# Rebuilding the borders of a seven-product MLP in an eight-core encoder kernel

## The chip, the cores and the metric

The kernel runs on the eight cores of one Trainium2 chip. Each core takes one sequence of the batch (2048 tokens, 1024 channels) through the whole network; the cores exchange nothing. The metric is the device time in microseconds (us) of the slowest core, as the median of several executions.

## The reference, cut to what matters

```python
def sq_relu_mlp(h, w_up, w_down):
    a = jax.nn.relu(h @ w_up)
    return (a * a) @ w_down
...
for i in range(2):
    h = rms_norm(x, norm_mix[i])
    x = x + (dilated_attention_mixer(h, ...) if i == 0 else short_conv_mixer(h, ...))
    x = x + sq_relu_mlp(rms_norm(x, norm_mlp[i]), *mlp_params[i])
return rms_norm(x, final_norm)
```

Layer 0 mixes tokens by attention, layer 1 by a gated convolution of width 3. Each layer ends in an MLP of 1024 to 4096 to 1024 channels. Input and output are float32; the kernel multiplies in bfloat16 and sums in float32.

## The kernel before

**Layout.** Everything lies transposed: channels on the 128 partitions, tokens along the free axis. The residual stream x is eight chunks of 128 channels by four tiles of 512 tokens (`xs(tt, c, ...)`, tt 0 to 3), in float32. The normalised stream h is the bfloat16 buffer `hT`. All buffers are offsets in one arena, and two buffers at the same offsets wait for each other.

**Order.** The program is a list of operations with the ranges that they read and write. A planner (`Prog.schedule`) gives each a start by assumed costs (`c_act`, `c_dve`, fixed formulas for GpSimd) and a priority `p.pri` (the lower goes first); for some operations it also picks the engine from a list of alternatives, whichever engine is free first. The result is one fixed in-order stream for each engine with semaphore waits. Where the real times differ from the assumed ones, an engine waits at its next instruction even if a later one is ready. The costs are those of all stages, attention too.

**The MLP.** Both matrix products go by blocks of two by two with seven block products in place of eight (Strassen's scheme in Winograd's form). `quad` is one such product: weights blocks A11, A12, A21, A22 and their sums S1 to S4; the operand's four blocks (two channel halves by two token tiles, 2q and 2q+1) and their sums T2, T3, T4. Seven products of four matmuls of 128x512 make 28 matmuls and fill four PSUM banks; there are eight banks, so two quads run interleaved. Token pair q=0 is tiles 0 and 1, q=1 is tiles 2 and 3. Inside a quad ScalarE (ACT) copies two partial results, VectorE (DVE) adds twice (line 371: once from SBUF and PSUM into the bank `bc`, once into the SBUF buffer `p5`), and the quad's last products wait for these.

- `Weights` loads one 128x2048 block set by a DMA that GpSimd (POOL) issues, into a ring of three buffers `Ws`, and makes four sums of 128x512 on DVE or POOL (line 1062). S1 overwrites A21. The two S-buffers `We` turn about.
- `h_sums(q)` makes T2, T3, T4 of a token pair from h: eight DVE instructions of 128x1024 (line 1036), in place over the second block. `up_evac` applies ReLU (ACT) and squares (line 1155 POOL or 1156 ACT), and `sums` makes the activations' block sums in four DVE instructions of 128x512 (line 1013). `down_evac` adds results to x.
- `mlp` runs four passes `pr` of a quarter of the 4096 hidden channels: in each, four `up` weight sets m=0..3 and four `down` sets, each with q=0 and q=1 together. In the last pass the down products of q=0 go by quads, and tiles 2 and 3 go plainly, 64 matmuls of 128x512 a tile, so that their norms can start tile by tile. For the plain part the four weight sets are loaded a second time, without sums. `tail` starts the norm of a tile.

**Norms.** `norm_tile` squares eight chunks, sums over channels, takes Ln and Exp on ACT, and scales with eight DVE instructions (line 374). The sum goes in one of two ways: `on_pe`, eight matmuls with a matrix of ones; or `square_sum`, seven float32 adds on POOL in a chain (line 371) and one matmul. Before, only each mixer's tile 3 (norms 1 and 3) and the two last half tiles go `on_pe`, besides the very first norm.

**Borders.** Border 1 is from the attention's output projection to MLP 0, border 2 from MLP 0 to the convolution, border 3 from the convolution's output projection to MLP 1, and the end is MLP 1's last pass with the final norm, whose eight chunks a tile are stored by one DMA each from SP (SyncE). At borders 1 and 3 the projection of tile tt is added to x by eight DVE instructions (`add_x`, line 371), then normalised; after tiles 1 and 3 `h_sums` follows. Its priority number is 8047 or 21047, that of an up quad about 10000 or 30000.

Of the kernel before, what the change touches and what calls it, by code (L numbers as in the profile page):

```python
# [21 lines left out]
U_NB = U_SM + 192  # L22
U_RS = U_NB + 2048
U_END = 106416
A_0, A_1 = U_V + 12288, U_W + 10752
# [24 lines left out]
class Prog:  # L50
# [58 lines left out]
    def schedule(self):  # L109
# [19 lines left out]
        qfree = {"sp": 0.0, "pool": 0.0}  # L129
# [165 lines left out]
def build_nc():  # L295
# [24 lines left out]
    with ExitStack() as st:  # L320
# [19 lines left out]
        def c_dve(n, fast):  # L340
            return 0.16 + (0.00053 if fast else 0.00104) * n
# [26 lines left out]

        def TT(eng, out, in0, in1, op, R, W, n, fast=False):
            cost = c_dve(n, fast) if eng == "dve" else 0.2 + 0.0019 * n  # L370
            return p.op(eng, lambda e: e.tensor_tensor(out=out, in0=in0, in1=in1, op=op), R, W, cost)  # L371

# [28 lines left out]
        nrt = [[B(o, 1024, True), B(U_NB, 1024, True)] for o in (0, A_0 + 5120, U_V + 11264, A_0 + 5120, U_V + 11264)]  # L401
# [60 lines left out]
        nsq = [[B(lo + 1024 * i, 1024, True) for i in range(5)] for lo in (A_0, A_0, U_V + 6144, A_0, U_HT + 10240)]  # L462
# [23 lines left out]
        def sq_at(gidx, c, c0, n):  # L486
            if gidx < 4:
                return h_ap(c, c0, n), h_r(c, c0, n)
            lo = 8192 + 256 * c
# [501 lines left out]
        def norm_x(gidx, tt, lo, n, fn):  # L991
            norm_tile(gidx, lambda c: xs(tt, c, lo, n), tt * 512 + lo, n, main.next(), fn, on_pe=n < 512 or (gidx in (1, 3) and tt == 3), after=11)
# [3 lines left out]
        hE = [[B(U_V + 6144 * q + 2048 * i, 2048) for i in range(3)] for q in range(2)]  # L996
        aB = [B(o, 4096) for o in (A_1, A_1 + 7168, A_1 + 14336, A_0)]
        aE = [[B(b.off + 4096 + 1536 * q, 1536) for q in range(2)] for b in aB]
        Ws = [B(U_W + 2048 * i, 2048) for i in range(3)]
        We = [B(U_W + 6144 + 1536 * i, 1536) for i in range(2)]  # L1000
        p5 = [B(o, 1024, True) for o in (U_W + 9216, U_C + C_O1, U_RS)]
        rb_ = [B(o, 512) for o in (U_W + 10240, U_OT + 15872, U_NB + 1024, U_NB + 1536)]
        ri, wn, en, pn = [0], [0], [0], [0]

        def sums(t, b11, b12, b21, b22, n, engs, pri):

            keep, p.pri = p.pri, pri
            for (o, i0, i1, op) in ((t[2], b22, b12, ALU.subtract), (b12, b12, b11, ALU.subtract),
                                    (t[0], b22, b12, ALU.subtract), (t[1], b21, t[0], ALU.subtract)):
                alts = []  # L1010
                for e_ in engs:
                    alts.append((e_, lambda e, o=o, i0=i0, i1=i1, op=op:
                                 e.tensor_tensor(out=o[0], in0=i0[0], in1=i1[0], op=op),  # L1013
# [420 lines left out]
```

How the kernel before makes its waits and increments, by code:

```python
        def run_stream(ename, eng):  # L249
            for o in streams[ename]:
                for key, v, d in o.waits:
                    eng.wait_ge(sems[key], 16 * v if key[0] == "c" else d.sig_idx)
                inst = o.fn(eng)
                if o.chan is not None:
                    inst.then_inc(sems[("c", o.chan)], 16)
                elif o.sig:
                    inst.then_inc(sems[("e", ename)], 1)
            for c, n in count.items():
                if chan_eng[c] == ename and know[ename].get(("c", c), 0) < n:
                    eng.wait_ge(sems[("c", c)], 16 * n)
```

## Time and profile before

| | |
|---|---|
| median of three runs | 1460.48 us (1460.13 to 1461.56) |
| the profiled execution: its own time | 1458.53 us |
| its span on the slowest core (core 5), first to last instruction | 1457.0 us |
| the other cores' spans | 1450.3 to 1456.4 us |
| TensorE (PE) busy | 1375.3 us, 94% |
| DVE, ACT, POOL busy | 985.4, 706.1, 535.2 us |
| mean granted clock of TensorE | 0.970 |

Busy time is a share of the whole span; what a stage is limited by shows only in that stage. "PEclk" is the granted clock as a share of 2.4 GHz: 1.00 is 2.4 GHz and 0.50 is 1.2 GHz.

### The profile page before, as it was taken

To read this page: it belongs to the slowest core of one execution; us is meant where nothing else is said; L and a number is where in the kernel's file an instruction comes from. 1 tells how busy PE (TensorE), PEld (TensorE's weight loads), DVE (VectorE), ACT (ScalarE), POOL (GpSimd) and SP (SyncE) were. 2 spreads that over 40 slices of the span, in tenths; PEclk is the share of its full clock that TensorE was granted. 3 is DMA by queue.
4 is the path that set the end of the run, shared out by engine and by line. 5 is a ranking of instruction groups with operands and counts; after the bars stand their busy time and mean duration, and the time that the engine had idled before them with its cause. 6 is when DMAs were issued, how large, how long until landed. Compare 5 with 4: busy or idle time off the path is not lost.

```text
span 1457.0 us, 21254 instructions; the slowest of 8 cores (1450.3 to 1457.0 us)
## 1 busy us (share of the span) xinstructions
PE 1375.3 (94%) x6777; PEld 631.7 (43%) x6777; DVE 985.4 (68%) x1429; ACT 706.1 (48%) x1183; POOL 535.2 (37%) x484
## 2 busy tenths in 40 slices
PE   4999999999799999999979899999799999999975
PEld 1566444433344444444434344444244444444434
DVE  3644788567976676776668644459876676776678
ACT  3664678543471551733723333333471652734733
POOL 5200001127543443433366222244343443433382
PEclk9999999679999999999999999999999999999998
DMA  9942634800022232222261533220022222222257
GB/s 244 208 93 64 134 105 129 223 30 1 0 46 47 40 51 45 46 44 35 45 101 28 73 44 43 33 42 1 15 44 44 44 44 44 45 44 44 45 107 198
DMA packets 46333, 98.78 MB, mean 68 GB/s; under 512 B 4640, under 2 KB 25488, under 8 KB 44176
## 3 DMA queue, kind: packets, MB, share of 16 engines
q0 software_dynamic: 37696, 73.67, 28.1%
q1 hardware_dynamic: 8528, 23.75, 5.7%
q8 instruction: 57, 0.93, 0.3%
q14 instruction: 52, 0.43, 0.1%
HBM read 135.83 MB, written 8.50 MB: 99 GB/s over the span
## 4 chain that ended last, share of the span: by engine, by line
PE 82%; DVE 7%; issue 3%; POOL 3%; DMA 3%; ACT 1%; DVEq 0%; POOLq 0%; ACTq 0%
PE psum L355 82%; DVE arena L374 4%; POOL arena L371 2%; DVE arena L371 2%; DMA arena<-xT 2%; DMA arena<-wup 1%; ACT arena L366 1%; DMA arena<-bias 0%; POOL arena L387 0%; DVE arena L1013 0%; DVE psum L371 0%; ACT arena L477 0%; POOL arena L1062 0%; DVE arena L1036 0%; POOL arena L1155 0%
## 5 line engine op out<-in xcount | busy, mean ns | idle before, releaser
L355 PE MATMUL psum<-arena 128*128 128x512 bf16 (+7 forms) x6777 | 1375.3, 367 | 71.0 <-ACT arena L499 15.7
L355 PEld LDWEIGHTS psum<-arena 128*128 128x128 bf16 (+2 forms) x6777 | 631.7, 102 | 814.3 <-issue 190.5
L371 DVE TENSOR_TENSOR arena<-arena,psum 128x512 f32<-128x512 f32 (+1 forms) x452 | 305.0, 685 | 236.4 <-PE psum L355 225.3
L371 POOL TENSOR_TENSOR arena<-arena 128x512 f32<-128x512 f32 (+2 forms) x123 | 166.2, 1356 | 152.2 <-DVE arena L374 87.9
L374 DVE SCALAR_TENSOR_TENSOR arena<-arena 128x512 bf16<-128x512 f32 (+2 forms) x232 | 193.7, 883 | 17.1 <-ACT arena L366 12.3
L366 ACT ACTIVATE arena<-psum 128x512 bf16<-128x512 f32 (+1 forms) x246 | 163.9, 684 | 83.9 <-PE psum L355 83.1
L1155 POOL TENSOR_TENSOR arena<-arena 128x512 bf16<-128x512 bf16 x91 | 115.6, 1279 | 215.2 <-ACT arena L366 214.9
L381 ACT COPY psum<-psum 128x512 f32<-128x512 f32 x120 | 68.8, 576 | 224.9 <-PE psum L355 164.2
L1013 DVE TENSOR_TENSOR arena<-arena 128x512 bf16<-128x512 bf16 x224 | 142.0, 650 | 12.7 <-ACT arena L1156 2.0
L371 DVE TENSOR_TENSOR psum<-arena,psum 128x512 f32<-128x512 f32 x120 | 83.4, 695 | 84.1 <-PE psum L355 82.9
L1062 POOL TENSOR_TENSOR arena<-arena 128x512 bf16<-128x512 bf16 x95 | 121.6, 1280 | 49.9 <-DVE arena L1062 19.4
L381 ACT COPY arena<-psum 128x512 f32<-128x512 f32 x155 | 90.5, 586 | 85.7 <-PE psum L355 85.1
L371 DVE TENSOR_TENSOR arena<-arena 128x2048 bf16<-128x2048 bf16 (+4 forms) x127 | 116.6, 959 | 22.0 <-ACT arena L366 14.9
L381 ACT CAST arena<-psum 128x512 bf16<-128x512 f32 (+2 forms) x148 | 85.6, 584 | 94.3 <-PE psum L355 91.9
L366 ACT ACTIVATE arena<-arena 128x512 f32<-128x512 f32 (+2 forms) x148 | 93.8, 642 | 63.8 <-DVE arena L371 48.1
L477 ACT ACTIVATE arena<-arena 128x512 f32<-128x512 f32 x92 | 57.4, 630 | 112.0 <-DVE arena L371 74.0
L1170 POOL TENSOR_TENSOR arena<-arena 128x512 f32<-128x512 f32 x34 | 43.4, 1276 | 181.1 <-DVE arena L371 181.1
L1062 DVE TENSOR_TENSOR arena<-arena 128x512 bf16<-128x512 bf16 x161 | 98.7, 613 | 14.0 <-DMA arena<-wup 4.6
L1156 ACT ACTIVATE arena<-arena 128x512 bf16<-128x512 bf16 x165 | 102.6, 628 | 9.3 <-ACT arena L366 0.7
L383 DVE CAST arena<-psum 128x512 bf16<-128x512 f32 (+2 forms) x28 | 20.2, 720 | 54.4 <-PE psum L355 54.3
L387 POOL DMA_DIRECT2D arena<-wqk x8 | 7.5, 932 | 89.9 <-PE psum L355 89.9
L366 ACT ACTIVATE arena<-psum,arena 128x512 f32<-128x512 f32 (+1 forms) x28 | 18.8, 670 | 38.6 <-PE psum L355 38.4
(30 smaller groups left out, 206.1 us busy)
## 6 DMA issues: line engine op xcount, KB each, us to landing
arena<-wdn POOLq DMA_DIRECT2D x40, 512.0 KB, 5.4
arena<-xT POOLq DMA_DIRECT2D x16, 1024.0 KB, 9.3
arena<-wup POOLq DMA_DIRECT2D x32, 512.0 KB, 5.4
arena<-arena SPq DMA_DIRECT2D x14, 512.0 KB, 4.2
arena<-scr SPq DMA_DIRECT2D x14, 512.0 KB, 6.2
arena<-win POOLq DMA_DIRECT2D x8, 768.0 KB, 9.2
outT<-arena SPq DMA_DIRECT2D x24, 256.0 KB, 3.7
arena<-wqk POOLq DMA_DIRECT2D x7, 512.0 KB, 10.4
```

What stands on the lines that cost most here:

```text
L355: i = e.matmul(o, lhsT=l, rhs=r, start=s0, stop=s1, skip_group_check=True)
L366: return p.op("act", lambda e: e.activation(out=out, in_=in_, func=func, **kw), R, W, c_act(n, ps) + (0.09 if scale is not None and not is ...
L371: return p.op(eng, lambda e: e.tensor_tensor(out=out, in0=in0, in1=in1, op=op), R, W, cost)
L374: return p.op("dve", lambda e: e.scalar_tensor_tensor(out=out, in0=in0, scalar=scalar, in1=in1, op0=op0, op1=op1), R, W, c_dve(n, False) + ...
L381: alts.append(("act", lambda e: e.copy(out=out, in_=in_), c_act(n) + more))
L383: alts.append((e_, lambda e: e.tensor_copy(out=out, in_=in_), c_dve(n, False) + more))
L477: p.op([("act", lambda e, o=o, i=xa: e.activation(out=o, in_=i, func=AF.Square), c_act(n, False)), ("dve", lambda e, o=o, i=xa: e.tensor_t ...
L1013: e.tensor_tensor(out=o[0], in0=i0[0], in1=i1[0], op=op),
L1062: e.tensor_tensor(out=o_[0], in0=a_[0], in1=b_[0], op=op), c)
L1155: p.op([("pool", lambda e: e.tensor_tensor(out=o, in0=r.ap, in1=r.ap, op=ALU.mult), 0.2 + 0.0019 * 512), ("act", lambda e: e.activation(ou ...
L1156: ("act", lambda e: e.activation(out=o, in_=r.ap, func=AF.Square), c_act(512, False))],
L1170: alts = [(e_, lambda e: e.tensor_tensor(out=xa, in0=xa, in1=more.ap, op=ALU.add), c) for e_, c in (("pool", 1.3), ("dve", c_dve(512, Fals ...
```

## The change

1. `ew`/`two`: one DVE (or POOL) instruction of 128x1024 makes two block sums whose operands lie at two offsets: three instructions a set where four were, for the activations and the weights. The signs of T2, T3 and S2 turn, so ACT copies with a factor of -1 and some adds become subtractions. `h_sums` keeps eight instructions, which may now also go to POOL.
2. First pass: the up quads run by token pairs: (m, q) = (0,0)(1,0), (2,0)(3,0), (3,1)(2,1), (0,1), (1,1). Weight sets 2 and 3 of this pass get room of their own, so that all four are loaded ahead.
3. Last pass: set 3 gets a buffer of its own and all four sets an S-buffer of 2048, so that A21 stays; the plain part uses the same weights, and the second load of four sets goes.
4. `on_pe` also for tile 2 of norms 1 and 3, tiles 2 and 3 of norm 2, and tiles 1 and 2 of the final norm.
5. The final norm's chunks 1, 2 and 5 of tiles 0 and 1 are scaled on ACT and multiplied on POOL in place of DVE. Stores carry two chunks; for the last 256 tokens two of the four go from ACT's queue.
6. The arena's offsets move, and three of the planner's costs: DVE in its fast form at least 0.6 us, POOL 0.35 + 0.002 n.

```diff
-def c_dve: return 0.16 + (0.00053 if fast else 0.00104) * n
+def c_dve: return max(0.6, 0.13 + 0.00053 * n) if fast else 0.16 + 0.00104 * n
...
-on_pe=n < 512 or (gidx in (1, 3) and tt == 3), after=11)
+on_pe=n < 512 or (gidx in (1, 3) and tt > 1) or (gidx == 2 and tt > 1) or (gidx == 4 and tt), after=11)
...
+        def ew(out, a, b, op, n, engs=("dve",)):
+            alts = [(e_, lambda e: e.tensor_tensor(out=out[0], in0=a[0], in1=b[0], op=op),
+                     c_dve(n, True) if e_ == "dve" else 0.25 + 0.002 * n) for e_ in engs]
+            p.op(alts, None, a[1] + b[1], out[1], None)
+        def two(x, y):
+            (ax, rx), (ay, ry) = x, y
+            return bass.AP(tensor=ax.tensor, offset=ax.offset,
+                           ap=[list(ax.ap[0]), [ay.offset - ax.offset, 2]] + [list(d) for d in ax.ap[1:]]), rx + ry
...
+        def a_sums(m, q):
...
+            ew(two(t3, b12), two(b12, b11), two(b22, b12), ALU.subtract, 1024)
+            ew(t2, b22, b12, ALU.add, 512)
+            ew(t4, b21, t2, ALU.subtract, 512)
...
-            CP(PS(bb), PS(ba), [PR(ba)], [PR(bb)], 512, ("act",))
+            ACT(PS(bb), PS(ba), AF.Copy, [PR(ba)], [PR(bb)], 512, scale=-1.0)
...
+                    for q in range(2):
+                        steps[m, q] = quad(W, h_op(q), up_evac(m, q, pri, pr < 3 or q == 0), pri)
+                    if pr:
+                        run(steps[m, 0], steps[m, 1])
+                if not pr:
+                    for x in (((0, 0), (1, 0)), ((2, 0), (3, 0)), ((3, 1), (2, 1)), ((0, 1),), ((1, 1),)):
+                        run(*[steps[y] for y in x])
...
-                W4 = [Weights(wdn_d[l][pr, m], pri + m - 60, False, bufs[m], W4[3].load) for m in range(4)]
+                exts = [B(z, 2048), B(z + 2048, 2048), B(U_W, 2048), B(H_E, 2048)]
+                W4 = [Weights(wdn_d[l][pr, m], b0 + 50 * m - 120, (B(z + 4096, 2048), "z") if m == 3 else None, exts[m])
+                      for m in range(4)]
...
+            if lo < 1024 and c in (1, 2, 5):
+                ACT(o, src[0], AF.Copy, [src[1], sm.r()], [r_], n, scale=g, ps=False)
+                TT("pool", o, o, nb_.ap[:, 0:n], ALU.mult, [r_, nb_.r(0, n)], [r_], n)
...
+                DMA("act" if lo >= 1792 and c in (5, 7) else "sp", ov[:, c - 1:c + 1, lo:lo + n],
```

## Rows read from the trace of the kernel before

**Rows 1.** The page's chain of waits, shares of the span by engine.

```profile
PE 82%; DVE 7%; issue 3%; POOL 3%; DMA 3%; ACT 1%; DVEq 0%; POOLq 0%; ACTq 0%
```

**Rows 2.** Windows, PE alone: stretch, busy us (matmuls), PEclk, DMA share, GB/s.

```profile
360.00:440.00 80.00, 70.91 (x312) 0.98 0.16 27
440.00:720.00 280.00, 280.00 (x1299) 1.00 0.25 44
720.00:826.00 106.00, 91.94 (x393) 0.94 0.45 67
1010.00:1090.00 80.00, 68.54 (x302) 0.96 0.14 24
1370.00:1446.30 76.30, 64.42 (x348) 0.96 0.53 125
```

**Rows 3.** Timeline of PE at the borders: start, length, what [idle before, releaser].

```profile
388.60 9.29 PE L355 MATMUL psum<-arena 128*128 128x512 bf16 x36 [3.42 <-DVE arena L1036]
400.07 5.34 PE L355 MATMUL psum<-arena 128*128 128x512 bf16 x24 [2.18 <-ACT psum L381]
...
747.38 3.57 PE L355 MATMUL psum<-arena 128*128 128x512 bf16 x8 [3.27 <-DMA arena<-wdn]
...
805.85 19.42 PE L355 MATMUL psum<-arena 128*128 128x512 bf16 x77 [2.83 <-DVE arena L374]
...
1038.63 10.24 PE L355 MATMUL psum<-arena 128*128 128x512 bf16 x36 [6.01 <-DVE arena L1036]
...
1398.68 2.75 PE L355 MATMUL psum<-arena 128*128 128x512 bf16 x12 [1.99 <-POOL arena L1062]
...
1434.41 11.14 PE L355 MATMUL psum<-arena 128*128 128x256 bf16 x79 [1.22 <-DVE arena L371]
```

**Rows 4.** Windows of PE: an attention stretch and two stretches behind stalls.

```profile
268.00:306.00 38.00, 38.00 (x125) 0.51 0.56 132
746.00:754.00 8.00, 6.40 (x16) 0.57 0.24 37
```

**Rows 5.** Timeline of DVE at borders 1 and 3.

```profile
375.37 10.68 DVE L374 SCALAR_TENSOR_TENSOR arena<-arena 128x512 bf16<-128x512 f32 x16
...
1016.00 4.86 DVE L371 TENSOR_TENSOR arena<-arena,psum 128x512 f32<-128x512 f32 x8
1020.78 15.30 DVE L374 SCALAR_TENSOR_TENSOR arena<-arena 128x512 bf16<-128x512 f32 x16
1036.00 4.89 DVE L1036 TENSOR_TENSOR arena<-arena 128x1024 bf16<-128x1024 bf16 x8
```

**Rows 6.** Groups of DVE at border 3, 975 to 998 us: busy, mean ns | idle.

```profile
L374 DVE SCALAR_TENSOR_TENSOR arena<-arena 128x512 bf16<-128x512 f32 x8 | 9.0, 1138 | 0.0
L371 DVE TENSOR_TENSOR arena<-arena,psum 128x512 f32<-128x512 f32 x13 | 8.7, 677 | 2.1 <-PE psum L355 2.0
```

**Rows 7.** Groups of POOL over the span.

```profile
L1062 POOL TENSOR_TENSOR arena<-arena 128x512 bf16<-128x512 bf16 x95 | 121.6, 1280 | 49.9 <-DVE arena L1062 19.4 <-PE psum L355 17.6 <-ACT arena L366 5.7
...
L371 POOL TENSOR_TENSOR arena<-arena 128x512 f32<-128x512 f32 x78 | 108.4, 1392 | 60.0 <-ACT arena L477 49.6 <-DVE arena L478 4.2 <-POOL arena L371 3.9
```

**Rows 8.** Timeline of ACT at border 3: the last norm's Exp.

```profile
1023.42 0.63 ACT L366 ACTIVATE arena<-arena 128x512 f32<-128x512 f32 x1
```

**Rows 9.** Group of DVE over the span: the activations' block sums.

```profile
L1013 DVE TENSOR_TENSOR arena<-arena 128x512 bf16<-128x512 bf16 x224 | 142.0, 650 | 12.7 <-ACT arena L1156 2.0 <-DVE arena L1013 1.7
```

**Rows 10.** The page's DMA issues: count, KB each, median us to landing.

```profile
arena<-wdn POOLq DMA_DIRECT2D x40, 512.0 KB, 5.4
...
arena<-win POOLq DMA_DIRECT2D x8, 768.0 KB, 9.2
outT<-arena SPq DMA_DIRECT2D x24, 256.0 KB, 3.7
```

**Rows 11.** Timelines of DVE and of SP's queue at the end.

```profile
1445.23 6.41 DVE L374 SCALAR_TENSOR_TENSOR arena<-arena 128x256 f32<-128x256 f32 x16
...
1412.59 41.68 SPq L387 DMA_DIRECT2D outT<-arena  x40
```

More of the change, by code:

```diff
@@ L991, in norm_x @@
         def norm_x(gidx, tt, lo, n, fn):
[L992 to L1000, printed above, removed]
+            norm_tile(gidx, lambda c: xs(tt, c, lo, n), tt * 512 + lo, n, main.next(), fn, on_pe=n < 512 or (gidx in (1, 3) and tt > 1) or (gidx == 2 and tt > 1) or (gidx == 4 and tt), after=11)
@@ new lines, in h_sums @@
+            for k in (0, 2):
+                b11, b12, b21, b22 = [blk(j, 2 * q + n, k) for j in range(2) for n in range(2)]
+                t2, t4, t3 = [(b.ap.rearrange("p (k t) -> p k t", k=4)[:, k:k + 2, :], [b.r(512 * k, 512 * k + 1024)])
+                              for b in hE[q]]
+                ew(t3, b12, b22, ALU.subtract, 1024, ("dve", "pool"))
+                ew(b12, b11, b12, ALU.subtract, 1024, ("dve", "pool"))
+                ew(t2, b22, b12, ALU.add, 1024, ("dve", "pool"))
+                ew(t4, b21, t2, ALU.subtract, 1024, ("dve", "pool"))
@@ L1049, in __init__ @@
                     buf, chan = buf
-                w.buf = buf
-                d = w.load = DMA("pool", buf.ap, dview, [], [buf.r()], chan, nfill(chan), 1 << 20)
+                if ext is None:
+                    ext = We[en[0] % 2]
+                    en[0] += 1
+                lo = [(buf, 0), (buf, 512), (buf, 1024), (buf, 1536), (ext, 0), (ext, 512), (ext, 1024), (buf, 1024)]
+                if ext.n == 2048:
+                    lo[2] = (ext, 1536)
+                w.at = [(b.ap[:, x:x + 512], [b.r(x, x + 512)]) for b, x in lo]
@@ L1159, in evac @@
                 if comb and len(done) == 4:
-                    t = [(aE[m][q].ap[:, 512 * k:512 * k + 512], aE[m][q].r(512 * k, 512 * k + 512)) for k in range(3)]
-                    sums(t, *[a_blk(m, j, 2 * q + k) for j in range(2) for k in range(2)], 512, ("dve",), pri + 1)
+                    p.pri = pri + 1
+                    a_sums(m, q)
             return evac
@@ L1175, in mlp @@
         def mlp(l, base, plain, tail):
+            z = aE[0][1].off
+            wn[0] = 0
             for pr in range(4):
                 b0 = base + 1000 * pr
+                steps = {}
                 for m in range(4):
                     pri = b0 + 50 * m
[L1180 to L1182 removed]
+                    buf = ext = None
+                    if pr == 0 and m > 1:
+                        ext = B(z + 3584, 2048) if m == 2 else B(z, 1536)
+                        buf = None if m == 2 else (B(z + 1536, 2048), "y")
+                    W = Weights(wup_d[l][4 * pr + m], pri - 120, buf, ext, rope_end[7] if l == pr == 0 and m < 2 else None)
+                    for q in range(2):
[5 more added lines that the diff above has]
+                        run(*[steps[y] for y in x])
+                    wn[0] += 2
                 b0 += 500
```

133 lines of the change are left out of this document (56 added, 77 removed).

## The prediction, made before the result

> **What bounds the kernel now.** I read the chain of waits first: four fifths of it are TensorE's own matmuls [rows 1], so only what makes PE wait, run at the lower clock or multiply more can move the time. The windows, one a stage, show where that is. Inside the MLP of layer 0 PE is busy for all of 280 us at the full clock [rows 2]; an instruction saved there on DVE or POOL is worth nothing. The four borders are different. Idle time is the window's length less its busy time: 9.1 us at border 1, 14.1 at border 2, 11.5 at border 3 and 11.9 at the end. The clock's cost is the share of PEclk missing from 1.00 times the length, since a stretch at half the clock does half the work: 1.6, 6.4, 3.2 and 3.1 us [rows 2]. Together the four lose 10.7, 20.5, 14.7 and 15.0 us, 60.9 in all. That is the purse that this change can draw on.
>
> The timeline of PE then says what each wait ends on [rows 3]. Borders 1 and 3: the block sums of h for the second token pair (3.42 and 6.01 us), then, at border 1, an ACT copy (2.18 us), where by the code weight set 3 still waits for set 0's buffer. Border 2: the load of the last weight set (3.27 us), and later a scaling on DVE (2.83 us). End: weight sums on POOL, and x not yet added up by DVE. Behind the stall at 747 us the granted clock is 0.57 over 8 us, of its two levels mostly the lower, 1.2 GHz [rows 4]. The Trainium skill, page "TensorE: Matmul & The Clock Gate", section "HAM oscillation — how this bites in real kernels", describes the same: a wait for data drops the clock and the next matmuls run slowly. The trace agrees, and the sum takes the loss from the rows alone.
>
> **Why the sums of h are late.** At border 3 DVE works without a gap from 1016.0 to 1040.9 us: eight adds of 0.61, sixteen scalings in 15.3 us, eight sums of 0.61 [rows 5]. It is late because of what POOL does beside it. While POOL makes its float32 norm adds (1.39 us each, [rows 7]), a scaling takes 1138 ns; the add with one operand in PSUM beside it takes 677 ns [rows 6]. Sixteen scalings at border 1, with little of POOL beside them, take 667 ns each [rows 5]. So one tile's seven POOL adds cost DVE up to 8 x 0.47 = 3.8 us. The Trainium skill, page "SBUF — State Buffer", section "Who interferes with whom", gives a rule for it: a DVE instruction with both inputs in SBUF and a GpSimd instruction that reads SBUF exclude each other, and the second waits for the first to end. The trace agrees (1138 against 677 ns). The rule speaks for part 4 of the change and against the block sums and products that parts 1 and 5 give to POOL.
>
> **Part 4, norm sums on PE.** Added: six tiles by seven matmuls, 42 x 280/1299 = 42 x 0.216 = 9.1 us of PE [rows 2], all of it at borders, and I charge all of it, 1.5 us at borders 1 and 3, 3.0 at border 2 and the end. Removed: 42 POOL adds, a chain of 7 x 1.39 = 9.7 us a tile, and their slowing of DVE, 3.8 us at each mixer's border.
>
> **Part 2, first pass by pairs.** Now PE has, after the projection, one quad of q=0 and pieces. Afterwards the first two quads give 32 matmuls before they need DVE, the next two open with 16, and 8 sum the norm: 56 x 0.216 = 12.1 us of cover. What must fit under it: from the end of the last add (1016.00 + 4.86) to the end of Exp (1023.42 + 0.63) 3.2 us [rows 5, 8], eight scalings at 0.667, eight sums at 0.61, and the two quads' first additions, 2 x 0.68: 3.2 + 5.3 + 4.9 + 1.4 = 14.8 us. These additions stand behind the norm because its priority number is lower. Left open is 2.7 us; I add 1.8 for the quads starting up again and some slow clock. Border 1: 4.5 us left of 10.7. At border 3 weight sums on POOL slow the scalings to 15.3/16 = 0.956 us [rows 5], 2.3 us more; with the rest of a clock drop as well, 6.0 of 14.7 is left. Sets 2 and 3 now wait at both borders for the projection's last matmul, since they lie where its operands were. Behind their DMA on POOL's queue stand their own sums and the squares of the first quads. A load takes 5.4 us [rows 10] and the quads before them at least 32 x 0.216 = 6.9, so this wait costs nothing; were the cover gone it would be 5.4 us. The second wait of border 1 (2.18 us and what follows) goes with the late set 3.
>
> **Part 3, last pass.** Eight loads of 512 KB go, and set 3 comes early. The 3.27 us wait and the restart behind it go; so does the late end of tile 3's norm, whose sum was a chain on POOL (the 2.83 us wait). From the end of the quads PE has tiles 2 and 3, 128 x 0.216 = 27.6 us, in which DVE must do sixteen adds (0.68) and twenty-four scalings (0.67 to 1.14): 27 to 38 us; tile 3's scalings have the convolution's first tiles as cover, 72 x 0.216 = 15.5 us. I leave 3.0 of 20.5 us at border 2. The kept weights hold the places of the convolution's second and third set until the plain part ends; such a load takes 9.2 us [rows 10] and has the first set's 96 matmuls, 20.7 us, to hide in. Behind these two issues POOL's queue holds only products of the convolution.
>
> **Part 5 and the end.** The scalings that leave DVE are six of 24 at full width. The six POOL products cost about 1.3 us each and slow DVE beside them by at most 6 x 0.47 = 2.8 us against 6 x 0.667 to 1.138 = 4.0 to 6.8 saved. DVE needs 8 x 0.68 + 8 x 0.67 = 10.8 us for a tile for which PE needs 13.8, so it keeps up; I leave 4.0 of 15.0 us, about one clock drop. After the last matmul (1446.3 us, where the last window closes [rows 2]) come 10.7 us of Ln, Exp, sixteen half scalings, of which eight are a backlog, and stores. SP's queue ends 2.6 us behind the last scaling (1454.27 against 1451.64) [rows 11]. With 20 stores in place of 40 and the last from ACT this queue no longer lags. A 256 KB store needs 3.7 us to land [rows 10]. I take 2.0 us gained, between 0 and the 2.6 us of lag plus half of the backlog (1.6). A store issued on ACT waits there for DVE's scaling; only the very last work is behind it.
>
> **Part 1 and the copies.** Fifty-six sets of activation sums [rows 9] and 64 of weights lose one instruction. A 1024-wide sum takes 0.61 us [rows 5], the 512-wide 0.65 on average [rows 9]; nothing in the trace has two operands at unrelated offsets, so the merged one costs from 0.61 to 1.30, and even the dearest equals what it replaces. PE is full there: zero, between 0 and a few tenths of a border's loss. The negated copies take the same engine and width: zero.
>
> **Part 6, the plan.** The new costs also reorder attention, where PE runs 38 us at a granted clock of 0.51 [rows 4]. I take zero, between -6 and +6 us, a third of the 19 us that this stretch loses.
>
> **The sum.** Left open: 4.5 + 3.0 + 6.0 + 4.0 = 17.5 us. Gain: 60.9 - 17.5 - 9.1 + 2.0 = 36.3 us. From the profiled execution's own 1458.5 us (its span of 1457.0 and 1.5 around it) that gives 1422.2; the median of the runs is 2.0 higher, so 1424.
>
> **Rivals.** *DVE stays late.* If block sums of h go to POOL, each costs about 2 x 1.28 = 2.56 us by its 512-wide row [rows 7] in place of 0.61; four of a border's last eight on POOL add up to 7.8 us, twice, and a second clock drop of some 3 us each. A plan that orders DVE badly in the last passes costs the same kind. That leaves gains of 10 to 26 us, say 18: 1442. By the rule of the Trainium skill's page "SBUF — State Buffer" cited above, DVE's own two-input instructions would stand still for these sums too, which would make this case dearer. For it: at equal time the planner takes whichever engine is free, and POOL is free then. Against it: the POOL adds that slow DVE now are gone.
>
> *The weights were not the wait.* If DVE's own additions hold PE at border 2 and at the end once the loads are away, half of these two stay, 17.8 us rather than 7.0: 1435. For it: at border 2 the second long wait ends on DVE. Against: the others there and at the end are put down to a DMA and to POOL [rows 3].
>
> *Slower: attention loses its clock.* The place is the attention stage before 268 us. If a plan with new costs makes PE wait there as it does at 747 us, the narrow matmuls that follow may stay at the lower level, as they do from 268 to 306 us. Each such microsecond costs half a microsecond; against a gain of 36 it decides from 72 more microseconds, a fall at about 196 us. Price at 80: 1428 + 36 = 1464. Against: of that stage only the planned order changes, none of its work.
>
> **Chances and range.** The forecast 0.55, weights not the wait 0.18, DVE late 0.17, slower 0.05, and 0.05 that small losses cancel all of it or most. Within 0.2% (3 us) is about what a measurement can tell from no change; the first three lie far beyond it. Faster 0.92, same 0.03, slower 0.05. The range reaches down to 1411, with 4 us left at the four borders together in place of 17.5, and up to 1443 to hold the first two rivals.
>
> **What the profile will show.** Right: PE in the windows of borders 1 and 3 without a wait of over 3 us, no wait on a load near the last pass, fewer wdn loads (32), the last store close behind the last scaling. Wrong: PE at borders 1 and 3 still ending its longest wait on sums of h, now with POOL's name among them; DVE full for 20 us behind the last quads; or a longer stretch at 0.5 of the clock before 306 us.

## The result

The changed kernel takes 1446.6 us (1445.1 to 1447.9) beside 1460.3 us for the kernel before: a ratio of 0.9907, with a 95% interval of 0.989 to 0.9924. It is faster by 13.7 us where 36 were forecast, and lies 3.6 us above the top of the range. In some executions two neighbouring cores ran some 20 us longer at a lower granted clock; stage times are given without such cores.

To see where the time went, I cut each core's span at events that all kernels have and took the median over the cores. Attention ends with the last Exp of 128x1024; border 1 then lasts to the squaring that ends the second pass's up products of MLP 0; middle 0 to the end of the last pass's up products; border 2 to the convolution's last ACT cast; border 3 to the same point of MLP 1 as border 1; middle 1; end. Attention's event counts by its end, the others by their starts. This table is worked out from the traces, in us.

```
kernel             attention border1 middle0 border2 border3 middle1   end
before                 303.8   225.8   193.4   238.6   217.9   193.4  80.3
after                  309.4   233.2   192.9   221.3   226.5   192.9  65.7
sums_dve               308.8   235.5   192.9   221.1   225.0   192.9  65.4
old_order              308.5   230.1   192.9   221.0   225.7   192.9  66.6
both                   308.2   227.0   192.9   221.0   217.0   192.9  66.9
old_costs              304.8   233.2   193.4   222.0   230.9   193.4  65.4
pairs_dve              308.0   233.1   192.9   220.1   220.9   192.9  65.3
pairs_dve_costs        304.7   233.4   194.1   221.7   216.5   193.4  65.5
pairs_dve_pool13       308.6   233.5   193.7   220.6   220.0   193.7  65.9
pairs_dve_last2        308.9   227.7   192.9   221.0   215.7   192.9  66.7
both_dve               308.2   223.5   193.5   221.0   212.9   192.9  65.4
both_dve_pool2         308.6   223.5   193.5   228.6   212.5   193.5  65.5
both_dve_pool4         306.7   223.5   193.5   221.0   212.8   192.9  81.5
both_dve_end           309.1   223.5   193.5   221.0   213.0   192.9  67.3
before_pe              304.6   225.7   193.4   238.6   217.6   193.5  73.5
both_dve_costs         303.8   225.4   193.4   221.7   214.3   193.4  65.2
both_dve_cpool         307.7   223.5   192.9   222.2   211.6   192.9  65.8
both_dve_pool13        308.0   223.6   193.6   221.0   212.7   192.9  66.2
both_dve_phased        304.3   224.6   193.5   221.0   213.5   193.6  65.7
```

Borders 2 and end gained 17.3 and 14.6 us. Borders 1 and 3, where a gain of 12 us was forecast, lost 7.4 and 8.6, and attention lost 5.6.

**The profile after.** The changed kernel's slowest core is core 0; its profiled execution took 1446.9 us with a span of 1445.4. The chain of waits, which answers to [rows 1]:

```profile
PE 88%; DVE 4%; issue 3%; DMA 2%; ACT 1%; POOL 1%; DVEq 0%; ACTq 0%; POOLq 0%
```

Windows of PE, which answer to [rows 2] (stretch, busy us, PEclk, DMA share, GB/s):

```profile
360.00:440.00 80.00, 67.13 (x280) 0.94 0.12 20
720.00:826.00 106.00, 104.53 (x477) 1.00 0.34 50
1000.00:1100.00 100.00, 84.38 (x347) 0.91 0.15 27
1360.00:1437.50 77.50, 76.47 (x421) 1.00 0.32 99
```

By the prediction's own reckoning (idle time and missing clock) border 1 loses 12.9 + 4.8 = 17.7 us where it lost 10.7; border 2 loses 1.5 and the end 1.0, where they lost 20.5 and 15.0. Border 3's window is 20 us longer than before's and loses 15.6 + 9.0 = 24.6. The timeline of PE, beside [rows 3], at borders 1, 3, 2 and the end:

```profile
391.37 2.91 PE L357 MATMUL psum<-arena 128*128 128x512 bf16 x8 [3.57 <-POOL arena L1011]
398.57 3.57 PE L357 MATMUL psum<-arena 128*128 128x512 bf16 x8 [4.29 <-DVE psum L373]
...
1038.82 1.86 PE L357 MATMUL psum<-arena 128*128 128x512 bf16 x4 [5.36 <-DVE arena L373]
...
1091.61 18.68 PE L357 MATMUL psum<-arena 128*128 128x512 bf16 x76 [3.23 <-DVE arena L1011]
```

```profile
773.45 86.92 PE L357 MATMUL psum<-arena 128*128 128x512 bf16 x394 [0.22 <-ACT arena L503]
...
1339.81 96.71 PE L357 MATMUL psum<-arena 128*128 128x512 bf16 x510
```

At border 2 and at the end no wait over 1 us is left: PE runs 96.7 us without a break to its last norm. At border 1 the two waits stand where they were and are longer, the first now on block sums (line 1011) that POOL makes. At border 3 the longest is 5.36 us where it was 6.01, for a quad's addition that stands on DVE behind sums of h, and a new one of 3.2 us ends the first pass. DVE shows why, beside [rows 5], at border 1 and then border 3:

```profile
360.65 10.31 DVE L376 SCALAR_TENSOR_TENSOR arena<-arena 128x512 bf16<-128x512 f32 x7
...
379.24 10.02 DVE L376 SCALAR_TENSOR_TENSOR arena<-arena 128x512 bf16<-128x512 f32 x15
393.41 4.41 DVE L1011 TENSOR_TENSOR arena<-arena 128x1024 bf16<-128x1024 bf16 x3 [4.16 <-POOL arena L1011]
...
1026.47 8.15 DVE L376 SCALAR_TENSOR_TENSOR arena<-arena 128x512 bf16<-128x512 f32 x8
1034.54 3.53 DVE L1011 TENSOR_TENSOR arena<-arena 128x1024 bf16<-128x1024 bf16 x3
1038.00 0.68 DVE L373 TENSOR_TENSOR arena<-psum,arena 128x512 f32<-128x512 f32 x1
```

And POOL at the same times:

```profile
362.87 7.55 POOL L1011 TENSOR_TENSOR arena<-arena 128x1024 bf16<-128x1024 bf16 x3 [11.59 <-DVE arena L376]
...
384.61 12.32 POOL L1011 TENSOR_TENSOR arena<-arena 128x1024 bf16<-128x1024 bf16 x4 [5.39 <-DMA arena<-wup]
...
1029.35 4.06 POOL L1011 TENSOR_TENSOR arena<-arena 128x1024 bf16<-128x1024 bf16 x2 [5.67 <-DVE arena L376]
```

At border 1 seven scalings of tile 1 take 10.31 us (1.47 each) while POOL makes three sums in 7.55; undisturbed they take 7 x 0.667 = 4.7 [rows 5]. So in POOL's 7.55 us DVE got 1.9 us of work done. A POOL sum of 1024 takes 2.0 to 3.1 us here. The last fifteen scalings of border 1, of tiles 2 and 3, run at 0.67 us; it is behind them that DVE waits 4.16 us for a sum that POOL holds. At border 3 the last eight scalings themselves are slow, 1.02 us each. POOL's four sums of 12.32 us start when a load lands; by the code two of them are the weight sums of sets 2 and 3, the others sums of h.

### The profile page after: what moved, and what is told of

It reads as the page before. It is cut to its first block, busy times and chain, and to the rows that moved or that the text cites. A ratio compares the mean times of both kernels' runs of the same rounds, so it can differ in the third digit from the quotient of the medians.

```text
span 1445.4 us, 20739 instructions; the slowest of 8 cores (1439.7 to 1445.4 us)
## 1 busy us (share of the span) xinstructions
PE 1370.8 (95%) x6695; PEld 636.4 (44%) x6819; DVE 959.2 (66%) x1296; ACT 707.9 (49%) x1189; POOL 535.1 (37%) x447
## 4 chain that ended last, share of the span: by engine, by line
PE 88%; DVE 4%; issue 3%; DMA 2%; ACT 1%; POOL 1%; DVEq 0%; ACTq 0%; POOLq 0%
PE psum L357 88%; DVE arena L376 2%; DVE arena L1011 1%; POOL arena L1011 1%; DVE arena L373 1%; DMA arena<-xT 1%; DMA arena<-bias 1%; ACT arena L368 0%; DMA arena<-wup 0%; DVE psum L373 0%; ACT arena L1160 0%; ACT arena L383 0%; ACT arena L503 0%; ACT psum L368 0%; ACT L503 0%
## 5 line engine op out<-in xcount | busy, mean ns | idle before, releaser
L357 PE MATMUL psum<-arena 128*128 128x512 bf16 (+5 forms) x6695 | 1370.8, 367 | 66.4 <-ACT arena L503 20.2
L373 DVE TENSOR_TENSOR arena<-arena,psum 128x512 f32<-128x512 f32 (+1 forms) x388 | 262.5, 686 | 184.6 <-PE psum L357 177.0
L1011 DVE TENSOR_TENSOR arena<-arena 128x512 bf16<-128x512 bf16 (+1 forms) x281 | 208.2, 773 | 42.0 <-POOL arena L1011 13.6
L1011 POOL TENSOR_TENSOR arena<-arena 128x1024 bf16<-128x1024 bf16 (+1 forms) x111 | 197.2, 1778 | 78.4 <-DVE arena L1011 31.0
L368 ACT ACTIVATE psum<-psum 128x512 f32<-128x512 f32 x120 | 70.7, 591 | 222.3 <-DVE arena L373 213.3
L1159 POOL TENSOR_TENSOR arena<-arena 128x512 bf16<-128x512 bf16 x85 | 97.9, 1157 | 193.2 <-ACT arena L368 192.3
L373 POOL TENSOR_TENSOR arena<-arena 128x512 f32<-128x512 f32 (+2 forms) x87 | 114.8, 1328 | 134.1 <-DVE arena L376 101.6
L373 DVE TENSOR_TENSOR arena<-arena 128x2048 bf16<-128x2048 bf16 (+4 forms) x127 | 115.6, 954 | 27.2 <-ACT arena L368 15.6
L503 ACT ACTIVATE arena<-arena 128x512 bf16<-128x512 f32 (+1 forms) x88 | 49.7, 593 | 61.7 <-DVE arena L373 60.7
L373 DVE TENSOR_TENSOR arena<-psum,arena 128x512 f32<-128x512 f32 x64 | 44.2, 691 | 36.7 <-PE psum L357 34.5
L481 ACT ACTIVATE arena<-arena 128x512 f32<-128x512 f32 x48 | 30.0, 631 | 53.7 <-DVE arena L373 47.7
## 6 DMA issues: line engine op xcount, KB each, us to landing
arena<-xT POOLq DMA_DIRECT2D x16, 1024.0 KB, 10.7
```

The costliest lines, as they stand in the source:

```text
L357: i = e.matmul(o, lhsT=l, rhs=r, start=s0, stop=s1, skip_group_check=True)
L368: return p.op("act", lambda e: e.activation(out=out, in_=in_, func=func, **kw), R, W, c_act(n, ps) + (0.09 if scale is not None and not is ...
L481: p.op([("act", lambda e, o=o, i=xa: e.activation(out=o, in_=i, func=AF.Square), c_act(n, False)), ("dve", lambda e, o=o, i=xa: e.tensor_t ...
L503: alts = [("act", lambda e, o=o, i=xa: e.activation(out=o, in_=i, func=AF.Square), c_act(n, False)), ("dve", lambda e, o=o, i=xa: e.tensor ...
L1011: alts = [(e_, lambda e: e.tensor_tensor(out=out[0], in0=a[0], in1=b[0], op=op), c_dve(n, True) if e_ == "dve" else 0.25 + 0.002 * n) for ...
L1159: p.op([("pool", lambda e: e.tensor_tensor(out=o, in0=r.ap, in1=r.ap, op=ALU.mult), 0.2 + 0.0019 * 512), ("act", lambda e: e.activation(ou ...
```

## The experiments

Seventeen kernels; each ratio is to the kernel before, measured beside it. Two sources put two-input sums on POOL: the sums of h, and, by the pair order, the weight sums of sets 2 and 3, which now land together behind the projection. Four kernels undo part of it.

**`sums_dve`**: sums of h on DVE alone.

```diff
-ew(t3, b12, b22, ALU.subtract, 1024, ("dve", "pool"))
+ew(t3, b12, b22, ALU.subtract, 1024)      # and the other three
```

> The changed kernel with the block sums of h on DVE alone again. Theory A (POOL's 1024-wide sums of h, 2.1 to 2.5 us each, hold both DVE and PE at borders 1 and 3): 10 to 16 us faster than the changed kernel, 1431 to 1437, with no DVE sum of h over 0.8 us while POOL has none, and no PE wait on a POOL sum there. Theory B (the order by token pairs and its end are the loss): within 3 us of 1446.6. Theory C (the planner's new costs moved the rest): within 3 us too.

Measured: 1445.1 us, ratio 0.9904 [0.9889, 0.992], no different from the changed kernel. The trace (core 5), POOL and DVE:

```profile
1023.95 11.03 POOL L1011 TENSOR_TENSOR arena<-arena 128x1024 bf16<-128x1024 bf16 x6 [6.28 <-DMA arena<-wup]
```

```profile
1022.17 11.80 DVE L376 SCALAR_TENSOR_TENSOR arena<-arena 128x512 bf16<-128x512 f32 x8
```

POOL's place beside the last scalings was taken at once by six weight sums, and the eight scalings take 11.80 us instead of 5.3.

**`old_order`**: the first pass in the order of before, sets 2 and 3 in before's buffers.

```diff
-                    if pr == 0 and m > 1:
-                        ext = B(z + 3584, 2048) if m == 2 else B(z, 1536)
-                        buf = None if m == 2 else (B(z + 1536, 2048), "y")
+                    if pr == 0 and m == 2:
+                        ext = aE[3][1]
...
-                    if pr:
-                        run(steps[m, 0], steps[m, 1])
-                if not pr:
-                    for x in (((0, 0), (1, 0)), ((2, 0), (3, 0)), ((3, 1), (2, 1)), ((0, 1),), ((1, 1),)):
-                        run(*[steps[y] for y in x])
-                    wn[0] += 2
+                    run(steps[m, 0], steps[m, 1])
```

> The changed kernel with the first pass in the order of before (each weight set with both token pairs) and set 2 and 3 in the buffers of before; all else as changed. Theory B: the loss at borders 1 and 3 goes, 8 to 15 us faster, 1432 to 1439. Theory A: POOL still makes sums of h, so the borders stay within 4 us of the changed kernel, 1443 to 1450, or get worse, since q=0 covers less.

Measured: 1441.0 us, 0.9875 [0.9857, 0.9892].

**`both`**: the two edits together.

> Both edits: sums of h on DVE, first pass in the order of before. Theory A: about as sums_dve without the cover that the pairs give, 1433 to 1441. Theory B: as old_order, 1432 to 1439, with sums_dve near 1446. If the pairs' order is good in itself, sums_dve beats this one by 3 us or more.

Measured: 1428.9 us, 0.9793 [0.9777, 0.9808]. Alone the edits bring 1.5 and 5.6 us, together 17.7. They don't add up: in `sums_dve` the second source took the place that the first had left on POOL.

**`old_costs`**: the planner's two old costs, nothing else.

```diff
-            return max(0.6, 0.13 + 0.00053 * n) if fast else 0.16 + 0.00104 * n
+            return 0.16 + (0.00053 if fast else 0.00104) * n
...
-... if eng == "dve" else 0.35 + 0.002 * n
+... if eng == "dve" else 0.2 + 0.0019 * n
```

> The changed kernel with the planner's two costs of before (DVE's fast form without its floor of 0.6, POOL 0.2 + 0.0019 n). Theory C: attention's end comes back by 3 to 5 us and the whole by as much or more, 1438 to 1443. Theories A and B: within 3 us of 1446.6 but for chance in the order.

Measured: 1447.2 us, 0.9916 [0.9899, 0.9934]: attention 4.6 us shorter, border 3 4.4 longer.

**`pairs_dve`** keeps the pair order, with all these sums on DVE: the edit of `sums_dve`, and the engines of a weight set's sums, which the first pass now sets by itself:

```diff
-                engs = ("dve", "pool")
...
+                                engs=("dve",) if pr == 0 and m > 1 else ("dve", "pool"))
```

> The first pass by pairs stays; the block sums of h and, of the first pass, the weight sums of sets 2 and 3 may go to DVE alone. Theory C (it is POOL's two-input sums beside DVE, from whichever source, that stretch DVE's last scalings and make the sums of h late; the two sources hide each other, so each alone brought 1 to 6 us and both together 18): borders 1 and 3 fall by 6 to 10 us each against the changed kernel, the last eight scalings before the sums of h at border 3 take 0.65 to 0.8 us each and not 1.0 to 1.5, and the time is 1424 to 1432 us, at or below the 1428.9 of the kernel with DVE sums in the old order. Theory B (the order by pairs is itself the loss, because sets 2 and 3 wait for the projection's last matmul and too few matmuls lie ready): 1440 us or more, with PE at border 3 still waiting over 4 us on DVE. Theory D (eight more DVE instructions are themselves too much for DVE at the border): 1433 to 1440.

Measured: 1435.9 us, 0.9847 [0.983, 0.9865]. DVE, then PE, on core 3:

```profile
1013.60 5.38 DVE L376 SCALAR_TENSOR_TENSOR arena<-arena 128x512 bf16<-128x512 f32 x8
1018.90 5.50 DVE L1011 TENSOR_TENSOR arena<-arena 128x1024 bf16<-128x1024 bf16 x9
```

```profile
1024.55 21.13 PE L357 MATMUL psum<-arena 128*128 128x512 bf16 x88 [4.83 <-DVE arena L1011]
1046.50 12.49 PE L357 MATMUL psum<-arena 128*128 128x512 bf16 x56 [0.82 <-ACT psum L368]
1059.65 1.02 PE L357 MATMUL psum<-arena 128*128 128x512 bf16 x4 [0.66 <-ACT psum L368]
1061.29 10.84 PE L357 MATMUL psum<-arena 128*128 128x512 bf16 x48 [0.61 <-DVE psum L373]
1075.36 54.94 PE L357 MATMUL psum<-arena 128*128 128x512 bf16 x246 [3.23 <-DVE arena L1011]
```

The scalings run at 0.67 us and the sums at 0.61, just the prediction's terms, and yet PE waits 4.8 us for them and loses 5.3 us more later in the pass. Theory C comes near at border 3, which is 5.6 us shorter than in the changed kernel, and fails at border 1 (233.1 beside 233.2 us), where PE waits 6.2 us for sums of h that DVE makes alone. The pair order costs something by itself.

**`both_dve`**: `both`, and the same two lines for sets 2 and 3.

> As the kernel with DVE sums of h in the old order (1428.9 us), and in addition the first pass's weight sums of sets 2 and 3 on DVE alone. Theory C: with the old order these loads come early, so their sums hardly meet the last scalings: 1425 to 1430 us, a change of under 4 us. Theory D: 1431 to 1436, since six more instructions are put on a DVE that is full.

Measured: 1420.5 us, 0.9744 [0.9729, 0.9759], better than either theory said. In the old order the same two edits to the sums bring 6.6 us at border 1 and 12.8 at border 3 (from `old_order`). PE on core 3 has one wait at border 3:

```profile
1015.28 10.60 PE L357 MATMUL psum<-arena 128*128 128x512 bf16 x40 [4.08 <-DVE arena L1011]
1026.28 103.98 PE L357 MATMUL psum<-arena 128*128 128x512 bf16 x481 [0.40 <-ACT psum L368]
```

**`pairs_dve_last2`**: `pairs_dve` with its last two quads interleaved.

```diff
-((3, 1), (2, 1)), ((0, 1),), ((1, 1),)):
+((3, 1), (2, 1)), ((0, 1), (1, 1))):
```

> Base: the kernel of 1435.9 us (first pass by pairs, sums of h and of weight sets 2 and 3 on DVE). The last two quads of the first pass, which run one after the other alone, run interleaved here. Theory L (the order by pairs costs what its two lone quads cost: gaps of 0.6 to 0.8 us inside them, where PE waits for ACT and DVE with nothing else to do, some 2 us at each of borders 1 and 3, and a wait of 3.2 us at the pass's end for activation sums): 3 to 8 us shorter, borders 1 and 3 each 2 to 4 us shorter. Theory S (it is the late loads of sets 2 and 3 and their sums): within 2 us of the base.

Measured: 1428.4 us, 0.979 [0.9775, 0.9804]; borders 1 and 3 are 5.4 and 5.2 us shorter. On core 3 of its trace the wait at the pass's end is gone:

```profile
1070.89 59.30 PE L357 MATMUL psum<-arena 128*128 128x512 bf16 x274 [0.27 <-DVE arena L1011]
```

A quad alone leaves PE idle while ACT and DVE work on its banks (0.66 and 0.61 us above), and the activation sums behind it come late (3.23 us). Of the 15.4 us between `pairs_dve` and `both_dve` 7.5 are these two quads; 7.9 stay with the pair order.

**Norm sums.** `both_dve_pool2`, `both_dve_pool4` and `both_dve_pool13` put the sums of one place back on POOL, in `both_dve`; `pairs_dve_pool13` does the last in `pairs_dve`.

```diff
-... (gidx in (1, 3) and tt > 1) or (gidx == 2 and tt > 1) or (gidx == 4 and tt) ...
+... (gidx in (1, 3) and tt > 1) or (gidx == 4 and tt) ...                              # pool2
+... (gidx in (1, 3) and tt > 1) or (gidx == 2 and tt > 1) ...                          # pool4
+... (gidx in (1, 3) and tt == 3) or (gidx == 2 and tt > 1) or (gidx == 4 and tt) ...   # pool13
```

> Base: the kernel of 1420.5 us (old order of the first pass, sums of h and of weight sets 2 and 3 on DVE). Here the sums of norm 2's tiles 2 and 3 are float32 additions on POOL again; the last pass keeps its weights. Theory W (at border 2 the second load of the weights was the wait, as the load's name at 747 us said): border 2 grows by 0 to 4 us, mostly from a late tile 3, less 3.0 us of matmuls saved. Theory N (the norm's chain on POOL was it): border 2 grows by 8 us or more.

Measured: 1430.0 us, 0.9798 [0.9782, 0.9815]; border 2 7.6 us longer, close to theory N's 8. DVE and PE on core 2:

```profile
760.85 11.40 DVE L376 SCALAR_TENSOR_TENSOR arena<-arena 128x512 bf16<-128x512 f32 x7
```

```profile
776.21 3.75 PE L357 MATMUL psum<-arena 128*128 128x512 bf16 x9 [3.77 <-DVE arena L373]
782.32 12.21 PE L357 MATMUL psum<-arena 128*128 128x512 bf16 x47 [2.36 <-DVE arena L373]
796.12 64.05 PE L357 MATMUL psum<-arena 128*128 128x512 bf16 x290 [1.60 <-POOL arena L373]
```

> The same base; the sums of the final norm's tiles 1 and 2 are on POOL again. Theory W: the end stage grows by 0 to 4 us. Theory N: by 6 us or more, with PE or the last scalings waiting on POOL.

Measured: 1440.1 us, 0.9869 [0.9848, 0.9889]; the end 16.1 us longer. It is the kernel before's end again, although the weights are kept. POOL on core 2 adds ten times in a row:

```profile
1385.29 15.59 POOL L373 TENSOR_TENSOR arena<-arena 128x512 f32<-128x512 f32 x10 [0.20 <-POOL arena L373]
```

> As the kernel with the pairs and all these sums on DVE, but tile 2 of norms 1 and 3 is summed again by seven float32 additions on POOL in place of seven matmuls. The prediction's step (those additions slow DVE by up to 3.8 us at each of these borders, the matmuls cost 1.5): 2 to 8 us longer than with the sums on TensorE, all of it in borders 1 and 3. Rival (by that time tile 2 is not on the path): 0 to 3 us shorter, the price of the matmuls.

Measured: 1439.4, 1440.7 and 1442.7 us in the executions without such cores; the ratio 0.9957 [0.9916, 0.9998] is mostly from the others. That is some 5 us above `pairs_dve`, but not where the prediction's step has it: borders 1 and 3 together are 0.5 us shorter, and the other stages add up to 3.3 us more; why stays open.

> The kernel of 1420.5 us, with tile 2 of norms 1 and 3 summed on POOL again. The prediction's step (seven float32 additions on POOL slow DVE by up to 3.8 us at each of these borders, the matmuls that replace them cost 1.5): borders 1 and 3 each 1 to 4 us longer. Rival (tile 2 lies off the path, since 0.8 us was all that this edit moved in these two borders with the order by pairs): 0 to 1.5 us shorter each.

Measured: 1421.9 us, 0.975 [0.9734, 0.9765]; the two borders within 0.2 us of `both_dve`.

**`before_pe`**: the kernel before with the norm sums of border 2 and the end on PE, and nothing else but room for squares.

```diff
-on_pe=n < 512 or (gidx in (1, 3) and tt == 3), after=11)
+on_pe=n < 512 or (gidx in (1, 3) and tt == 3) or (gidx == 2 and tt > 1) or (gidx == 4 and tt), after=11)
```

> The kernel before, with nothing of the change but this: the sums of norm 2's tiles 2 and 3 and of the final norm's tiles 1 and 2 are on TensorE (and room for the final norm's squares). It still loads the last pass's weights twice. Theory N (the norm's chain of additions on POOL was what the end waited for, and 8 of 17 us at border 2): the end falls by 10 us or more, border 2 by 4 to 8, the time is 1438 to 1446 us. Theory W+N (both parts are needed, each hides the other, as at borders 1 and 3): the end falls by under 6 us, border 2 by under 4, the time is 1450 us or more.

Measured: 1449.7 and 1450.2 us in the executions without such cores, 0.9942 [0.9921, 0.9963]. Border 2 gains nothing, the end 6.8 us. PE on core 3 at border 2:

```profile
746.92 3.57 PE L355 MATMUL psum<-arena 128*128 128x512 bf16 x8 [3.43 <-ACT psum L381]
...
767.66 12.86 PE L355 MATMUL psum<-arena 128*128 128x512 bf16 x51 [3.18 <-DVE arena L371]
```

With the chain on POOL gone, the quads still stall around the weights and DVE's additions. So neither part alone takes border 2's loss: the kept weights, with the rest of the change but without the sums, bring 10.0 us (228.6 in `both_dve_pool2` against 238.6), the sums alone 0, both 17.6. At the end the same three bring -1.2 (the new stores included), 6.8 and 14.9.

**`both_dve_end`**: six chunks back to DVE, all stores from SP.

```diff
-            if lo < 1024 and c in (1, 2, 5):
+            if False:
...
-                DMA("act" if lo >= 1792 and c in (5, 7) else "sp", ...
+                DMA("sp", ...
```

> The same base; all 24 full-width scalings of the final norm are on DVE again (none split between ACT and POOL), and all stores go from SP, still two chunks each. The prediction gave these parts 2.0 us for the stores and 1 to 4 us of DVE time that need not be on the path: 1 to 5 us longer, all in the end stage. Rival: 0, since DVE keeps up without this help.

Measured: 1423.6 us, 0.9751 [0.9736, 0.9766]; the end 1.9 us longer.

**Planner costs.** `pairs_dve_costs` and `both_dve_costs` are those kernels with the edit of `old_costs`; `both_dve_cpool` has POOL's old cost alone; `both_dve_phased` has DVE's old cost for attention only.

> As the kernel with the pairs and all these sums on DVE, and in addition the planner's costs of before for DVE and POOL. The attention stage grew by 5.6 us from before to after, and with the old costs it fell back by 4.6. Theory of the plan: attention 4 to 5 us shorter, and, since the sums have no choice of engine any more, the borders unchanged: 4 to 5 us below the same kernel with the new costs. If the costs also order the borders: the 4.4 us that border 3 lost with the old costs come back as a loss, and the time is the same within 1 us.

Measured: 1435.0 and 1435.7 us in the executions without such cores; the ratio 0.9949 [0.9909, 0.9989] is mostly from the others. Attention is 3.3 us shorter, and border 3 is 4.4 shorter too, which neither theory had; the other stages are 3.8 longer, and the slowest core is as slow as in `pairs_dve`.

> The kernel of 1420.5 us (old order of the first pass, sums of h and of weight sets 2 and 3 on DVE) with the planner's costs of before for DVE and POOL. If the costs lengthen attention alone: attention 3 to 5 us shorter, the rest as it was, 1415.5 to 1417.5 us. If they also order the borders: attention shorter, borders 1 and 3 longer by as much, 1419 to 1424 us.

Measured: 1422.2 us, 0.9752 [0.9736, 0.9767]: attention 4.4 us shorter, borders 1 and 3 together 3.3 longer, the rest 0.9, as the second theory has it.

> The same kernel with POOL's cost of before alone (the new DVE cost stays). Attention and the convolution use POOL's formula for many 512-wide additions and products, the DVE floor of 0.6 us only for narrow ones: if POOL's cost is the cause, attention is 3 to 5 us shorter as with both old costs; if DVE's floor is, it stays within 1 us.

Measured: 1420.9 us, 0.9741 [0.9723, 0.9758]; attention 307.7. So it is not POOL's cost that lengthens attention, and DVE's floor is left.

> The kernel of 1420.5 us, in which the planner uses DVE's old cost (no floor of 0.6 us) for the attention stage and the new one from the MLP on. If the floor lengthens attention and shortens the borders, as the two runs with old costs suggest: attention back at 304 us and the borders unchanged, 1416 to 1417.5 us. If attention's order only shifts where its own stall lies, the same 1420.5 within 1 us.

Measured: 1419.4 us, 0.9733 [0.9719, 0.9748]. Attention falls by 3.9 us, by DVE's floor alone; the other stages together grow by 2.7, and the 1.1 us left in the median are less than a measurement tells. Why the later stages give it back stays open.

## Why the prediction was wrong

**Border 1 and 3: the step that failed is part 2, "What must fit under it".** It forecast 4.7 and 7.2 us gained, and 7.4 and 8.6 were lost. POOL's new work at border 1 and the order's other end had no price in the sum, two of its terms were too good, and the slowing that part 4 removes was not what these waits hung on.

*POOL.* The scalings were put at 0.667 us and the sums at 0.61. At border 3 the last scalings took 1.02 us beside POOL's sums, and the sums of h on DVE 1.2; at border 1 the last scalings kept their 0.67, but DVE stood 4.16 us for a sum on POOL, and its own sums took up to 1.5. The prediction knew the rule and had its row [rows 6], and even the rival, "DVE stays late". It gave POOL's sums of h a chance of 0.17, charged weight sums 2.3 us at border 3 and none at border 1, and wrote of the late sets 2 and 3 that "this wait costs nothing": the DMA was hidden, but the six sums that it released were not followed to the engine beside them. Shown: with both sources gone from POOL the scalings take 0.67 us, and the borders fall by 5.7 us in the pair order and by 19.4 in the old one. The rival's mechanism alone was not it either (`sums_dve`).

*The sum's own terms.* In the pair order POOL is not enough to explain border 1. In `pairs_dve` nothing runs on POOL there, scalings and sums have the forecast's prices, and PE still waits 6.2 us at border 1 and 4.8 at border 3, where 2.7 were left open. From the end of the last add to the end of Exp the sum has 3.2 us; here it is 5.4 us at border 1 and 4.7 at border 3, on each of the eight cores. In that time DVE scales tile 2, which the sum leaves out: at border 1 all sixteen scalings stand behind the last add, as [rows 5] shows for border 3 before, and at 0.667 us they take 10.7 where the sum has 3.2 + 5.3 = 8.5. (At border 3 twelve stand behind it; why Exp is late there stays open.) The cover came as counted at border 3 (54 or 55 matmuls in the trace, 56 forecast); at border 1 the trace has 46 or 47. DVE, ACT and PE on core 2, border 1:

```profile
375.02 0.69 DVE L373 TENSOR_TENSOR arena<-arena,psum 128x512 f32<-128x512 f32 x1 [1.25 <-PE psum L357]
375.63 5.38 DVE L376 SCALAR_TENSOR_TENSOR arena<-arena 128x512 bf16<-128x512 f32 x8
381.22 5.39 DVE L376 SCALAR_TENSOR_TENSOR arena<-arena 128x512 bf16<-128x512 f32 x8 [0.21 <-ACT arena L368]
386.52 5.50 DVE L1011 TENSOR_TENSOR arena<-arena 128x1024 bf16<-128x1024 bf16 x9
```

```profile
380.49 0.63 ACT L368 ACTIVATE arena<-arena 128x512 f32<-128x512 f32 x1
```

```profile
392.17 23.02 PE L357 MATMUL psum<-arena 128*128 128x512 bf16 x96 [6.17 <-DVE arena L1011]
```

*The order's other end.* Two quads run alone at the end of the pass. `pairs_dve_last2` prices that at 10.6 us over both borders, 7.5 in the whole.

*Part 4* counted POOL's slowing of DVE, up to 3.8 us at each mixer's border, as gone with tile 2's chain. Undoing it moved the two borders together by 0.1 to 0.5 us, and not upwards. The slow scalings of 1138 ns are real, but they are tile 0's, beside the chain of tile 1, which the change leaves on POOL. Tile 1's, beside tile 2's chain, take 1.2 us each, and PE does not wait for them. The last sixteen, for which it waits, run undisturbed although the chain is back. DVE in `both_dve_pool13`, core 3, border 3:

```profile
1002.91 10.68 DVE L376 SCALAR_TENSOR_TENSOR arena<-arena 128x512 bf16<-128x512 f32 x16
```

That is 0.667 us each. In the kernel before the same sixteen took 15.3 us [rows 5]; what stood beside them were weight sums, as the prediction says, and not the chain that part 4 removes.

From after to `both_dve` the two borders fall by 23.3 us, 7.3 below the kernel before; 11.9 were forecast. The order in which they fall: 6.5 with sets 2 and 3 on DVE (after -0.8 from the sums of h), 10.6 with the lone quads paired, 7.0 with the old order. The shares depend on the sequence, since the causes hide each other. What the 7.0 us of the old order consist of stays open.

**Border 2 and the end: right in what they did, too small.** 14.5 and 10.0 us were forecast, 17.3 and 14.6 measured. Left open were 3.0 and 4.0 us; by the prediction's reckoning 1.5 and 1.0 stayed. The cause at the end was put on the weights as well as on POOL. The runs show the chain on POOL as the larger: with it the end is as long as before, whatever becomes of the weights. The rival "the weights were not the wait" was right for the end, in that keeping them brought nothing there alone, but not in its price. The rows picked for the end [rows 3] named weight sums and DVE's additions; the trace of the kernel before has the chain (line 371 on POOL) between them, in three waits of 0.61, 1.69 and 1.87 us, two of which are:

```profile
1420.48 8.20 PE L355 MATMUL psum<-arena 128*128 128x512 bf16 x57 [1.69 <-POOL arena L371]
1430.55 0.38 PE L355 MATMUL psum<-arena 128*128 128x512 bf16 x1 [1.87 <-POOL arena L371]
```

A name alone would not have priced it, though: in `both_dve_pool4`, where only the chain is back, PE's longest wait at the end names DVE (core 2):

```profile
1413.63 2.72 PE L357 MATMUL psum<-arena 128*128 128x256 bf16 x12 [3.71 <-DVE arena L373]
```

The DMA counts and the tail came as forecast:

```profile
arena<-wdn POOLq DMA_DIRECT2D x32, 512.0 KB, 5.1
...
outT<-arena SPq DMA_DIRECT2D x12, 512.0 KB, 3.4
```

```profile
1436.20 6.42 DVE L376 SCALAR_TENSOR_TENSOR arena<-arena 128x256 f32<-128x256 f32 x16
```

From the last matmul (1437.2 us) to the end of the span are 8.2 us where there were 10.7; 2.0 were forecast of these 2.5, and `both_dve_end` prices part 5 at 1.9 us of the end.

**Part 1** was put at zero and the middles are 0.5 us shorter each. **Part 6** was put at zero with 6 us either way: attention is 5.6 us longer, and DVE's old cost alone brings 3.9 back (`both_dve_phased`). The rival that attention loses its clock named the place, the sign and, as far as the traces tell, the mechanism, at a far larger size. Up to attention's end the missing share of the clock adds up to 20.5 us before and 25.6 after, the idle time of PE to 24.5 and 26.8 (medians over the cores, worked out from the traces; the two overlap). PE on core 4, before and after:

```profile
0.00:310.00 310.00, 287.81 (x1778) 0.93 0.62 144
```

```profile
0.00:310.00 310.00, 283.36 (x1754) 0.91 0.59 141
```

So two of the prediction's signs of being wrong came: POOL's name on a wait for sums of h, at border 1, and more slow clock in attention.

## What to carry to other kernels

Follow a moved load past its landing: the instructions that it releases run somewhere, and beside what they run counts more than whether the load is hidden. When the undoing of one suspect changes nothing, undo two together before dropping it; here 1.5 and 5.6 us alone were 17.7 together, and at border 2 parts worth 10.0 and 0 alone were worth 17.6. When an order gains cover at its start, price its end as well.

## What the runs showed of the hardware

The price of the contention: a DVE scaling with two inputs in SBUF takes 0.67 us undisturbed, 1.0 to 1.5 us beside POOL's 1024-wide bf16 sums, and up to 1.63 us beside its float32 chain (11.40 / 7). The Trainium skill, page "SBUF — State Buffer", section "Who interferes with whom", says that a DVE instruction with two SBUF inputs contends with a GpSimd instruction that reads SBUF, for ports that are an exclusive lock. The trace agrees: in 7.55 us of POOL's sums DVE got 1.9 us of work done.

A third clock level. Behind the wait at 1038 us in the changed kernel the granted clock is 0.50, that is 1.2 GHz:

```profile
1038.00:1046.00 8.00, 6.01 (x14) 0.50 0.01 3
```

But in `pairs_dve_pool13` two neighbouring cores (0 and 1) came out of border 3's wait at 0.81, neither of the two levels, and held it for 150 us of matmuls, while the six others ran at 0.98 to 1.00; in the next 50 us, as busy as these, both are back at 0.97. Windows of PE on core 0, then on core 2:

```profile
1040.00:1190.00 150.00, 146.56 (x549) 0.81 0.21 36
```

```profile
1040.00:1190.00 150.00, 143.97 (x657) 0.99 0.23 39
```

The matmul records agree: 146.56 / 549 = 0.267 us each beside 0.219. It befell other pairs in other executions, more in some kernels than in others, and cost some 20 us. The Trainium skill, page "TensorE: Matmul & The Clock Gate", section "Seeing it yourself", knows a third state of 13/16 that takes a whole die and lasts as long as the load; in this execution it held two cores of a die, and ended while the load went on. What chooses the pair and the kernel stays open.
